# A hybrid attention and state-space layer on eight cores: the scans and the states made from them as two pieces a block apart, and the cosines' absolute value a block sooner

## The chip, the cores and the metric

The kernel runs on the 8 cores of one Trainium2 chip. Each core has TensorE (PE), VectorE (DVE), ScalarE (ACT), GpSimd (POOL) and SyncE (SP), and each engine runs its own instructions in order. The time is device microseconds of the slowest core. The kernel takes 937.97 us, the median of 2 runs (937.23 and 938.71).

## What is computed

One layer of a streaming encoder over 2048 positions of width 1024. After a normalisation and one wide projection three branches run side by side: attention with low-rank queries and keys (8 heads, causal in chunks of 64), attention with forget gates (8 heads, causal), and a diagonal complex state space (32 groups of 16 channels, 64 states each). The branches are gated, projected, merged and added to the input. The part that matters here is the state space:

```python
def s5_branch(u, lam_re, lam_im, log_dt, b_re, b_im, c_re, c_im, d_skip, w_glu, b_glu):
    ...
    mag = jnp.exp(lr * dt)
    a_re = mag * jnp.cos(li * dt)
    a_im = mag * jnp.sin(li * dt)
    ...
    _, _, x_re, x_im = lax.associative_scan(_ssm_combine, (a_re_full, a_im_full, bu_re, bu_im), axis=1)
    y = (jnp.einsum('bsgn,gcn->bsgc', x_re, c_re.astype(jnp.float32))
         - jnp.einsum('bsgn,gcn->bsgc', x_im, c_im.astype(jnp.float32)))
```

## The kernel before

Each core owns 256 of the 2048 positions as queries; keys and values of all positions are made on every core. The kernel has a front (projections, to about 540 us of the profile), the attention stage `attend` (to about 850 us) and the merge. The cores do not wait for one another.

**Attention.** `attend` walks through 16 heads, each in 6 blocks of scores (`BLOCKS`), so n runs from 0 to 95, with i, b = divmod(n, 6). Every engine has a loop over n, written out by hand; engines meet only in semaphores. For block n TensorE writes the scores transposed (`score`, L1637), ScalarE makes the exponentials (`weights`, L1777), and TensorE weighs the values two blocks later (`weigh`, L1654; LAG is 2). In blocks b = 0, 1 and 2 of head i TensorE also computes two pieces each of the scores of head i + 1 (`window`, L1607) in two banks in turn, and VectorE reduces each to its maximum (`window`, L1883). After the sixth piece it makes the negated maximum (L1888), which TensorE turns into a row in b = 3 (`row`, L1617) and VectorE copies in b = 4 (`row`, L1895). A piece can be written once the one two uses before it was reduced. In b = 2 ScalarE copies the weighed values of the head before (`copy_y`, L1783), which the first `weigh` of the next head waits for. In b = 3 TensorE turns them and in b = 4 VectorE divides them (`norm_y`, L1906 and L1908).

**The state space** is worked off between these, in 8 batches of four groups; the text calls a batch "group i", i from 0 to 7. `at_phase(n, ph)` gives the i for which block n is phase ph: n = 5 + 11 i + ph. Periods overlap: phase 11 of i is phase 0 of i + 1. The phases:

- 0, 3, 4: inputs and rows are turned on TensorE and copied by ScalarE (`turned_inputs`, `own_inputs`, `turned_rows`); at 0 VectorE rounds the angles (`whole_turns`, L1962 and L1963), then GpSimd subtracts (L1550) and they are ready
- 5: TensorE makes the blocks (`toeplitz`), ScalarE copies them (`blocks_of`, L1822) and makes the waves (`waves`): the sine (L1809), the absolute value of the angle (L1810) and, from that, the cosine (L1813). A sine needs a table of its own, loaded ahead of L1809, and the next exponential loads its own again
- 6, 7: TensorE makes the drives of the two pairs of groups (`drive_of`)
- 7, 9: VectorE turns the drives of pair 0 and pair 1 back by the waves (`turn_back`, L1932 to L1934)
- 8, 10: `scan` for pair 0 and pair 1: the sum of the drives (L1942), two scans (L1944), and five small products and sums that turn the scanned states of the core's own positions forward by the waves (L1951 to L1955), the last of which raises `x_ready`
- 12: TensorE makes the outputs (`outputs`, L1722 and L1723), which wait for the `x_ready` of both pairs; on its queue they stand behind `score` and `window` of their block and ahead of `row` and `weigh`

When the waves are ready, GpSimd makes the next group's angles (L1545) and, once TensorE's blocks are done, its rows (L1559, L1560, L1561).

VectorE's order in block n: `row` (b = 4), the reduces of `window` (b = 0, 1, 2), the gates near the end, `turn_back`, `norm_y` (b = 4), and last its `state_space(n)` with `whole_turns`, `add_skip` and `scan`. ScalarE's order: `copy_y` (b = 2), `weights(n)`, gates, `state_space(n)` with the waves last.

Of the kernel before, what the change touches and what calls it, by code (L numbers as in the profile page):

```python
# [28 lines left out]
ACT = mybir.ActivationFunctionType  # L29
# [24 lines left out]
GB = 4  # L54
# [1265 lines left out]
def attend(nc, a, keep):  # L1320
# [41 lines left out]
    def at_phase(n, ph):  # L1362

        i, rest = divmod(n - START - ph, PERIOD)
        return i if rest == 0 and 0 <= i < NB else None

    with ExitStack() as ctx:
# [34 lines left out]
        arg, whole = (m.sb(n, [P, GB, TC]) for n in ("arg", "whole"))  # L1402
        waves_ = m.sb("waves", [P, 2 * GB, TC])
        sin_t, cos_t = (waves_[:, j * GB:(j + 1) * GB, :] for j in range(2))
# [20 lines left out]
        turns_ready, whole_ready, angles, folded, waves_ready, driven, drive_used, x_ready = m.sems(  # L1425
            "turns_ready", "whole_ready", "angles", "folded", "waves_ready", "driven", "drive_used", "x_ready")
# [8 lines left out]
        with nc.Block(no_gpsimd_drain=True) as block:  # L1435
# [333 lines left out]
            def _(act):  # L1769
# [23 lines left out]
                def turned_inputs(i, j):  # L1793
                    act.wait_ge(u_turned, 2 * i + j + 1)
                    act.wait_ge(driven, 2 * i)
                    nc.scalar.activation(uT[:, 2 * j:2 * j + 2, :, :].rearrange("p g h c -> p (g h c)"), (bank_a, bank_b)[j][:, :],
                                         ACT.Copy).then_inc(u_ready, 1)

                def own_inputs(i):
# [3 lines left out]
                    src = uT[:, :, :, :].rearrange("p g h c -> p g (h c)").rearrange("p g (j c) -> p g j c", j=NCH)[:, :, :, NC_ // NCH - STEP:]  # L1803
                    nc.scalar.activation(u_own[:, :, :].rearrange("p g (j c) -> p g j c", j=NCH), src, ACT.Copy).then_inc(u_own_ready, 1)

                def waves(i):
                    act.wait_ge(angles, i + 1)
                    act.wait_ge(x_ready, 2 * i)
                    nc.scalar.activation(sin_t[:, :, :], arg[:, :, :], ACT.Sin, scale=6.283185).then_inc(waves_ready, 1)  # L1809
                    nc.scalar.activation(cos_t[:, :, :], arg[:, :, :], ACT.Abs).then_inc(folded, 1)  # L1810
                    act.wait_ge(folded, i + 1)
                    act.wait_ge(consts, SS_SET)
                    nc.scalar.activation(cos_t[:, :, :], cos_t[:, :, :], ACT.Sin, scale=-6.283185, bias=quarter[:, 0:1]).then_inc(waves_ready, 1)  # L1813
# [30 lines left out]
                def state_space(n):  # L1844
                    for ph, work in ((-1, group_inputs), (13, copy_outputs), (14, turned_outputs), (0, lambda i: turned_inputs(i, 0)),
                                     (3, lambda i: turned_inputs(i, 1)), (3, own_inputs), (4, turned_rows),
                                     (5, blocks_of), (5, waves)):
                        i = at_phase(n, ph)
                        if i is not None:
                            work(i)  # L1850
# [5 lines left out]
                for n in range(NB_ + LAG):  # L1856
                    i, b = divmod(n, PB)
# [10 lines left out]
            def _(dve):  # L1868
# [8 lines left out]
                def window(i, n):  # L1877
                    t, w = WINDOWS[n]
                    use = s_at["window", i, n]

                    r = slice(CHUNK if w == 2 * t + 1 else 0, P)
                    dve.wait_ge(s_done, use + 1)
                    v.tensor_reduce(chunk_max[r, i % 2, t, w:w + 1], s_ps[use % 2][r, :], AX.X, ALU.max).then_inc(s_out, 1)  # L1883
                    if n == len(WINDOWS) - 1:
                        dve.wait_ge(s_out, use + 1)
                        if i >= 2:
                            dve.wait_ge(row_ready, i - 1)
                        v.tensor_reduce(neg_max[:, i % 2, :], chunk_max[:, i % 2, :, :], AX.X, ALU.max, negate=True).then_inc(max_ready, 1)  # L1888

                def row(i):  # L1890
                    x = heads[i][0]
                    use = s_at["row", i, 0]
                    r = slice(dims[x], dims[x] + 1)
                    dve.wait_ge(s_done, use + 1)
                    v.tensor_copy(q_in_sb[i % KB][r, :], s_ps[use % 2][r, 0:OWN]).then_inc(s_out, 1)  # L1895
                    dve.wait_ge(s_out, use + 1)
                    dve.sem_inc(row_ready, 1)  # L1897
# [13 lines left out]
                def gate_fox():  # L1911
                    dve.wait_ge(silu_in, 16 * OT)
                    for t in range(OT):
                        tt(y_tok[:, t, WIDTH:], y_tok[:, t, WIDTH:], silu[:, t, WIDTH:2 * WIDTH], ALU.mult).then_inc(fox_gated, 1)

                def rest_of_gated(g):
                    use = s_at["gate", g, 0]
                    dve.wait_ge(gate_leads, g + 1)
                    at = (slice(None), slice(2 * g, 2 * g + 2), slice(None))
                    tt(gate_rest[at].rearrange("p e s -> p (e s)"), s_ps[use % 2][:, :],  # L1920
                       gate_lead[at].rearrange("p e s -> p (e s)").bitcast(F32), ALU.subtract).then_inc(s_out, 1)
# [4 lines left out]
                def turn_back(i, pair):  # L1926

                    bank = (bank_b, bank_a)[pair][:, :].rearrange("p (e c) -> p e c", e=2)
                    gs = slice(2 * pair, 2 * pair + 2)
                    dve.wait_ge(driven, 2 * i + pair + 1)  # L1930
                    dve.wait_ge(waves_ready, 2 * i + 2)
                    st.do(tt(drive[:, :, :], bank, cos_t[:, gs, 1:TC], ALU.mult))  # L1932
                    st.do(tt(drive2[re, :, :], bank[im], sin_t[im, gs, 1:TC], ALU.mult))
                    v.scalar_tensor_tensor(out=drive2[im, :, :], in0=bank[re], scalar=-1.0, in1=sin_t[re, gs, 1:TC],  # L1934
                                           op0=ALU.mult, op1=ALU.mult).then_inc(drive_used, 1)

                def scan(i, pair):

                    at, gs = i * GB + 2 * pair, slice(2 * pair, 2 * pair + 2)
                    dve.wait_ge(drive_used, 2 * i + pair + 1)  # L1940
                    st.join()
                    st.then(tt(drive[:, :, :], drive[:, :, :], drive2[:, :, :], ALU.add))  # L1942
                    for e in range(2):
                        st.do(v.tensor_tensor_scan(z[:, e, 1:NC_ + 1], mag8[:, at + e:at + e + 1].to_broadcast([P, NC_]),  # L1944
                                                   drive[:, e, :], 0.0, ALU.mult, ALU.add))
                    st.join()
                    if pair == 0:
                        dve.wait_ge(ss_done, i)
                    steps = own_steps(z[:, :, 0:NC_])
                    cos_own, sin_own = (own_steps(wave[:, gs, 0:NC_]) for wave in (cos_t, sin_t))  # L1950
                    st.do(tt(by_chunk(xc[:, gs, :]), steps, cos_own, ALU.mult))  # L1951
                    st.do(tt(by_chunk(xs[im, gs, :]), steps[re], sin_own[re], ALU.mult))
                    st.then(tt(by_chunk(xs[re, gs, :]), steps[im], sin_own[im], ALU.mult))
                    st.do(tt(xc[re, gs, :], xc[re, gs, :], xs[re, gs, :], ALU.subtract))
                    tt(xc[im, gs, :], xc[im, gs, :], xs[im, gs, :], ALU.add).then_inc(x_ready, 1)  # L1955
# [11 lines left out]
                    tt(k_out[:, STEP - 1, :, :], k_out[:, STEP - 1, :, :], skip[:, i * GB:(i + 1) * GB, :], ALU.add).then_inc(k_ready, 1)  # L1967

                def state_space(n):
                    for ph, work in ((0, whole_turns), (6, add_skip), *((8 + 2 * j, lambda i, j=j: scan(i, j)) for j in range(2))):  # L1970
                        i = at_phase(n, ph)
                        if i is not None:
                            work(i)
# [6 lines left out]
                for n in range(NB_ + LAG):  # L1980
                    i, b = divmod(n, PB)
                    if b == LAG + 2 and i + 1 < NH:
                        row(i + 1)
                    if i + 1 < NH:
                        for w in WIN_AT.get(b, ()):
                            window(i + 1, w)
                    if n == GATE_AT - PB:
                        gate_fox()
                    if GATE_AT < n <= GATE_AT + 2:
                        rest_of_gated(n - GATE_AT - 1)  # L1990
                    for pair in range(2):
                        if at_phase(n, 7 + 2 * pair) is not None:
                            turn_back(at_phase(n, 7 + 2 * pair), pair)
                    if b == LAG + 2 and 1 <= i < NH:
                        norm_y(i - 1)
                    state_space(n)
# [384 lines left out]
```

## Time and profile before

| what | value |
|---|---|
| median of 2 runs | 937.97 us (937.23 to 938.71) |
| the profiled execution's own time | 930.22 us |
| its span, slowest core (core 1) | 928.5 us |
| spans of the 8 cores | 902.3 to 928.5 us |
| mean granted clock of TensorE, by core | 0.948 to 0.958 of full speed |
| TensorE busy | 846.5 us (91% of the span) |
| VectorE busy | 501.4 us (54%) |
| ScalarE busy | 424.3 us (46%) |
| GpSimd busy | 202.4 us (22%) |

The profile is one execution, read on its slowest core. An engine's idle time counts only where that engine is the one that sets the end, or where the one that does waits for it. The granted clock has two levels, 0.50 (1.2 GHz) and 1.00 (2.4 GHz); a mean between them is a share of time at each.

### The profile page before, as it was taken

To read this page: it belongs to the slowest core of one execution; us is meant where nothing else is said; L and a number is where in the kernel's file an instruction comes from. 1 tells how busy PE (TensorE), PEld (TensorE's weight loads), DVE (VectorE), ACT (ScalarE), POOL (GpSimd) and SP (SyncE) were. 2 spreads that over 40 slices of the span, in tenths; PEclk is the share of its full clock that TensorE was granted. 3 is DMA by queue.
4 is the path that set the end of the run, shared out by engine and by line. 5 is a ranking of instruction groups with operands and counts; after the bars stand their busy time and mean duration, and the time that the engine had idled before them with its cause. 6 is when DMAs were issued, how large, how long until landed. Compare 5 with 4: busy or idle time off the path is not lost. (4 is left out here: it accounts for less than half of the span.)

```text
span 928.5 us, 12218 instructions; the slowest of 8 cores (902.3 to 928.5 us)
## 1 busy us (share of the span) xinstructions
PE 846.5 (91%) x4378; PEld 688.2 (74%) x4378; DVE 501.4 (54%) x1141; ACT 424.3 (46%) x709; POOL 202.4 (22%) x224
## 2 busy tenths in 40 slices
PE   4899988799999999999999969889888898887988
PEld 4677867588888888888888438677677687676866
DVE  3788877633334252534334433756745855873592
ACT  4687666533424333433344134463453554362450
POOL 3104451101101111111110125343253253400000
PEclk9999998889999999999999968898799999897999
DMA  7987999624342425242512493443445457513741
GB/s 184 315 251 206 274 259 281 187 75 100 130 134 84 137 80 137 96 136 101 157 61 81 122 226 102 101 109 79 106 84 120 88 131 228 145 24 94 270 136 46
DMA packets 66596, 131.74 MB, mean 142 GB/s; under 512 B 6072, under 2 KB 36536, under 8 KB 64584
## 3 DMA queue, kind: packets, MB, share of 16 engines
q1 hardware_dynamic: 62728, 118.46, 45.6%
q0 software_dynamic: 3808, 12.51, 4.2%
q8 instruction: 35, 0.57, 0.3%
q14 instruction: 25, 0.20, 0.1%
HBM read 96.14 MB, written 34.80 MB: 141 GB/s over the span
## 5 line engine op out<-in xcount | busy, mean ns | idle before, releaser
L1777 ACT ACTIVATE at_probs<-at_st 128x512 f32<-128x512 f32 (+1 forms) x96 | 49.5, 526 | 134.3 <-PE at_st L1637 72.2
L1883 DVE TENSOR_REDUCE at_chunk_max<-at_s 128x1 f32<-128x512 f32 x96 | 65.0, 691 | 68.8 <-PE at_s L1607 37.3
L1637 PE MATMUL at_st<-at_q,at_k 67*128 67x64 f32 (+7 forms) x512 | 101.4, 334 | 0.4 <-DVEq L1897 0.4
L1654 PE MATMUL at_o<-at_probs,at_v 128*66 128x64 f32 (+3 forms) x512 | 96.5, 325 | 4.7 <-issue 4.7
L934 POOL TENSOR_TENSOR ke_x<-key_xT,ke_x 128x1024 fp32r<-128x1024 f32 x15 | 35.9, 2393 | 271.8 <-ACT ke_x L1033 271.8
L113 PE MATMUL ow_blk<-ow_w_rest,ow_x_lead 128*128 128x512 f32 (+1 forms) x176 | 71.0, 403 | 22.6 <-DVE ow_w_rest L584 22.5
L1637 PEld LDWEIGHTS at_st<-at_q,at_k 67*128 67x128 f32 (+1 forms) x512 | 83.3, 207 | 7.1 <-DVEq L1897 1.2
L1131 DVE RECIPROCAL key_rstd<-key_rstd 128x1 f32<-128x1 f32 x16 | 2.6, 163 | 141.1 <-ACT key_rstd L1040 140.9
L1654 PEld LDWEIGHTS at_o<-at_probs,at_v 128*66 128x66 f32 x512 | 60.8, 149 | 20.2 <-issue 11.5
L475 ACT ACTIVATE ow_w_lead<-ow_w_raw,gain 128x512 fp32r<-128x512 f32 (+1 forms) x88 | 56.1, 696 | 33.4 <-DMA ow_w_raw<-in_w_own 23.0
L114 PE MATMUL ow_blk<-ow_w_lead,ow_x_lead 128*128 128x512 f32 (+1 forms) x176 | 69.3, 394 | 0.0
L584 DVE SCALAR_TENSOR_TENSOR ow_w_rest<-ow_w_raw,gain,ow_w_lead 128x512 fp32r<-128x512 f32 (+1 forms) x88 | 59.3, 735 | 18.4 <-ACT ow_w_lead L475 17.8
L115 PE MATMUL ow_blk<-ow_w_lead,ow_x_rest 128*128 128x512 f32 (+1 forms) x176 | 69.2, 393 | 0.0
L1607 PE MATMUL at_s<-at_k,at_q 67*128 67x512 f32 (+1 forms) x96 | 45.2, 528 | 18.7 <-DVE at_chunk_max L1883 9.7
L113 PEld LDWEIGHTS ow_blk<-ow_w_rest,ow_x_lead 128*128 128x128 f32 x176 | 34.4, 196 | 32.0 <-DVE ow_w_rest L584 13.3
L113 PE MATMUL ke_k<-key_rest,ke_x 128*128 128x512 f32 x120 | 48.2, 402 | 0.0
L113 PE MATMUL ke_v<-ke_v_rest,ke_x 128*128 128x512 f32 x120 | 48.0, 400 | 0.0
L113 PE MATMUL ke_u<-ke_u_rest,ke_x 128*128 128x512 f32 x120 | 48.0, 400 | 0.0
L114 PE MATMUL ke_k<-key_lead,ke_x 128*128 128x512 f32 x120 | 47.7, 398 | 0.0
L115 PE MATMUL ke_k<-key_lead,ke_x 128*128 128x512 f32 x120 | 47.5, 396 | 0.0
L115 PE MATMUL ke_v<-ke_v_lead,ke_x 128*128 128x512 f32 x120 | 47.1, 392 | 0.0
L114 PE MATMUL ke_v<-ke_v_lead,ke_x 128*128 128x512 f32 x120 | 46.9, 391 | 0.0
(412 smaller groups left out, 2007.9 us busy)
## 6 DMA issues: line engine op xcount, KB each, us to landing
ow_w_raw<-in_w_own SPq DMA_DIRECT2D x40, 512.0 KB, 7.5
w_mix<-in_w_mix SPq DMA_DIRECT2D x20, 512.0 KB, 7.0
key_xT<-in_xT SPq DMA_DIRECT2D x16, 512.0 KB, 6.8
key_tok<-in_x SPq DMA_DIRECT2D x16, 512.0 KB, 6.4
key_w<-in_w_key SPq DMA_DIRECT2D x24, 256.0 KB, 6.8
scratch_fv<-ke_fv_out SPq DMA_DIRECT2D x16, 264.0 KB, 3.6
scratch_mv<-ke_mv_out SPq DMA_DIRECT2D x16, 264.0 KB, 2.1
at_v<-scratch_fv SPq DMA_DIRECT2D x4, 1056.0 KB, 8.8
```

Of the source, the lines that this page charges most:

```text
L113: nc.tensor.matmul(out, v[0](k), w[1](k), start=first and k == 0, stop=False)
L114: nc.tensor.matmul(out, v[0](k), w[0](k), start=False, stop=False)
L115: ins = nc.tensor.matmul(out, v[1](k), w[0](k), start=False, stop=last and k == blocks - 1)
L475: nc.scalar.activation(w_lead[:, n % RING, k, 0:width], w_raw[:, n % RING, k, 0:width], ACT.Copy, scale=gain[:, row:row + 1]).then_inc(w_l ...
L584: ins = v.scalar_tensor_tensor(out=w_rest[:, n % RING, k, 0:width], in0=w_raw[:, n % RING, k, 0:width], scalar=gain[:, row:row + 1], in1=w ...
L934: pool.tensor_tensor(x_rest[:, place(t), :, :], xT[:, t % 2, :, :], x_lead[:, place(t), :, :].bitcast(F32), ALU.subtract).then_inc(x_split, 1)
L1131: nc.vector.reciprocal(rstd[:, t:t + 1], rstd[:, t:t + 1]).then_inc(rstd_ready, 1)
L1607: ins = nc.tensor.matmul(bank[:, :], q_in_sb[i % KB][0:full[x], t * P:(t + 1) * P], k_in_sb[i % KB][0:full[x], w * CH:(w + 1) * CH], start ...
L1637: ins = nc.tensor.matmul(out, k[0:f, ks].bitcast(F32), q[0:f, qs].bitcast(F32), start=True, stop=not diagonal)
L1654: ins = nc.tensor.matmul(out, values[i // 2 % 2][:, kt, i % 2, :], probs[:, n % RING, ps], start=kt == 0, stop=kt == NT - 1)
L1777: nc.scalar.activation(probs[:, n % RING, 0:cols], st_ps[n % ST][:, 0:cols], ACT.Exp).then_inc(probs_ready, 1)
L1883: v.tensor_reduce(chunk_max[r, i % 2, t, w:w + 1], s_ps[use % 2][r, :], AX.X, ALU.max).then_inc(s_out, 1)
```

## The change

On VectorE, `scan(i, pair)` keeps the sum of the drives and the two scans. The five products and sums, with the wait for `ss_done` ahead of the first pair's, become `own_states(i, pair)`, which runs a block later: at phases 9 and 11 in place of 8 and 10. In the loop it stands behind the row and the reduces of its block, and ahead of the gates, `turn_back`, `norm_y` and `state_space`.

On ScalarE the absolute value becomes `fold(i)`, at phase 4, behind `turned_rows`; it takes the waits for the angles and for the states of the group before with it. `waves(i)` keeps the two sines at phase 5.

```diff
--- before.py
+++ after.py
@@ -1803,11 +1803,15 @@
                     src = uT[:, :, :, :].rearrange("p g h c -> p g (h c)").rearrange("p g (j c) -> p g j c", j=NCH)[:, :, :, NC_ // NCH - STEP:]
                     nc.scalar.activation(u_own[:, :, :].rearrange("p g (j c) -> p g j c", j=NCH), src, ACT.Copy).then_inc(u_own_ready, 1)
 
+                def fold(i):
+                    act.wait_ge(angles, i + 1)
+                    act.wait_ge(x_ready, 2 * i)
+                    nc.scalar.activation(cos_t[:, :, :], arg[:, :, :], ACT.Abs).then_inc(folded, 1)
+
                 def waves(i):
                     act.wait_ge(angles, i + 1)
                     act.wait_ge(x_ready, 2 * i)
                     nc.scalar.activation(sin_t[:, :, :], arg[:, :, :], ACT.Sin, scale=6.283185).then_inc(waves_ready, 1)
-                    nc.scalar.activation(cos_t[:, :, :], arg[:, :, :], ACT.Abs).then_inc(folded, 1)
                     act.wait_ge(folded, i + 1)
                     act.wait_ge(consts, SS_SET)
                     nc.scalar.activation(cos_t[:, :, :], cos_t[:, :, :], ACT.Sin, scale=-6.283185, bias=quarter[:, 0:1]).then_inc(waves_ready, 1)
@@ -1844,7 +1848,7 @@
                 def state_space(n):
                     for ph, work in ((-1, group_inputs), (13, copy_outputs), (14, turned_outputs), (0, lambda i: turned_inputs(i, 0)),
                                      (3, lambda i: turned_inputs(i, 1)), (3, own_inputs), (4, turned_rows),
-                                     (5, blocks_of), (5, waves)):
+                                     (4, fold), (5, blocks_of), (5, waves)):
                         i = at_phase(n, ph)
                         if i is not None:
                             work(i)
@@ -1936,13 +1940,17 @@
 
                 def scan(i, pair):
 
-                    at, gs = i * GB + 2 * pair, slice(2 * pair, 2 * pair + 2)
+                    at = i * GB + 2 * pair
                     dve.wait_ge(drive_used, 2 * i + pair + 1)
                     st.join()
                     st.then(tt(drive[:, :, :], drive[:, :, :], drive2[:, :, :], ALU.add))
                     for e in range(2):
                         st.do(v.tensor_tensor_scan(z[:, e, 1:NC_ + 1], mag8[:, at + e:at + e + 1].to_broadcast([P, NC_]),
                                                    drive[:, e, :], 0.0, ALU.mult, ALU.add))
+
+                def own_states(i, pair):
+
+                    gs = slice(2 * pair, 2 * pair + 2)
                     st.join()
                     if pair == 0:
                         dve.wait_ge(ss_done, i)
@@ -1967,7 +1975,8 @@
                     tt(k_out[:, STEP - 1, :, :], k_out[:, STEP - 1, :, :], skip[:, i * GB:(i + 1) * GB, :], ALU.add).then_inc(k_ready, 1)
 
                 def state_space(n):
-                    for ph, work in ((0, whole_turns), (6, add_skip), *((8 + 2 * j, lambda i, j=j: scan(i, j)) for j in range(2))):
+                    for ph, work in ((0, whole_turns), (6, add_skip),
+                                     (8, lambda i: scan(i, 0)), (10, lambda i: scan(i, 1))):
                         i = at_phase(n, ph)
                         if i is not None:
                             work(i)
@@ -1984,6 +1993,9 @@
                     if i + 1 < NH:
                         for w in WIN_AT.get(b, ()):
                             window(i + 1, w)
+                    for pair in range(2):
+                        if at_phase(n, 9 + 2 * pair) is not None:
+                            own_states(at_phase(n, 9 + 2 * pair), pair)
                     if n == GATE_AT - PB:
                         gate_fox()
                     if GATE_AT < n <= GATE_AT + 2:
```

## Rows read from the trace of the kernel before

**Rows 1.** Waits of TensorE, 575 to 850 us: total us, times, longest us.

```profile
PE at_s L1607 <- DVE at_chunk_max L1883: 8.8, 6, 2.6
PE at_s L1617 <- DVE at_neg_max L1888: 8.3, 3, 3.9
PE at_b L1722 <- issue: 4.7, 2, 3.0
PE at_o L1654 <- issue: 4.7, 3, 2.8
```

**Rows 2.** Busy time by stretch: PE, PEld, DVE, ACT, POOL, PEclk, DMA share, GB/s.

```profile
593.40:600.20 6.80, 6.77 (x28) 5.72 (x28) 6.23 (x15) 1.20 (x2) 0.00 (x0) 0.50 0.01 2
661.60:671.90 10.30, 10.15 (x37) 7.39 (x38) 9.82 (x20) 1.96 (x4) 0.00 (x0) 0.50 0.40 107
...
575.00:850.00 275.00, 240.61 (x1503) 197.08 (x1501) 171.89 (x340) 129.73 (x209) 91.51 (x68) 0.91 0.43 103
```

**Rows 3.** Timeline of VectorE, group 0: start, length, instruction, [idle before, releaser].

```profile
587.26 1.80 DVE L1942 TENSOR_TENSOR at_drive<-at_drive 128x512 f32<-128x512 f32 x1
...
590.41 0.23 DVE L1951 TENSOR_TENSOR at_xc<-at_z,at_waves 128x64 f32<-128x64 f32 x1
...
591.67 1.42 DVE L1883 TENSOR_REDUCE at_chunk_max<-at_s 128x1 f32<-128x512 f32 x2
593.12 0.16 DVE L1888 TENSOR_REDUCE at_neg_max<-at_chunk_max 128x2 fp32r<-128x8 f32 x1
...
598.53 0.22 DVE L1955 TENSOR_TENSOR at_xc<-at_xc,at_xs 64x64 f32<-64x64 f32 x1
```

**Rows 4.** Timeline of TensorE, group 0.

```profile
593.43 0.66 PE L1617 MATMUL at_s<-at_ident_r,at_neg_max 128*128 128x128 f32 x2 [3.90 <-DVE at_neg_max L1888]
...
600.98 0.41 PE L1722 MATMUL at_b<-at_toep,at_u_own 128*32 128x128 f32 x2
```

**Rows 5.** Timeline of ScalarE, group 0.

```profile
577.07 0.60 ACT L1777 ACTIVATE at_probs<-at_st 128x512 f32<-128x512 f32 x1 [1.54 <-PE at_st L1639]
...
578.65 1.28 ACT L1809 ACT_TABLE_LOAD   x1
...
580.91 1.04 ACT L1810 ACTIVATE at_waves<-at_arg 128x1028 f32<-128x1028 f32 x1
581.99 1.15 ACT L1813 ACTIVATE at_waves<-at_waves,at_quarter 128x1028 f32<-128x1028 f32 x1
```

**Rows 6.** Timeline of GpSimd, group 0.

```profile
587.23 1.28 POOL L1561 TENSOR_TENSOR at_h_rows<-at_tmp 128x512 f32<-128x512 f32 x1
```

**Rows 7.** VectorE by line, 575 to 850 us: busy us, mean ns, idle before.

```profile
L1944 DVE TENSOR_TENSOR_SCAN at_z<-at_par,at_drive 128x256 f32<-128x256 f32 x32 | 25.0, 824 | 0.6
L1942 DVE TENSOR_TENSOR at_drive<-at_drive 128x512 f32<-128x512 f32 x16 | 13.3, 831 | 0.2
...
L1932 DVE TENSOR_TENSOR at_drive<-at_b,at_waves 128x512 f32<-128x512 f32 x8 | 5.5, 690 | 10.4 <-ACT at_waves L1813 10.3
```

**Rows 8.** Timeline of TensorE in groups 2, 3 and 6.

```profile
661.75 1.52 PE L1607 MATMUL at_s<-at_k,at_q 67*128 67x512 f32 x2 [2.59 <-DVE at_chunk_max L1883]
...
670.78 0.64 PE L1722 MATMUL at_b<-at_toep,at_u_own 128*32 128x128 f32 x2
...
688.80 1.83 PE L1654 MATMUL at_o<-at_probs,at_v 128*66 128x256 f32 x4 [2.84 <-issue]
...
707.04 0.64 PE L1722 MATMUL at_b<-at_toep,at_u_own 128*32 128x128 f32 x2
...
806.53 0.41 PE L1722 MATMUL at_b<-at_toep,at_u_own 128*32 128x128 f32 x2
```

**Rows 9.** Timeline of VectorE in groups 2, 3 and 6: the last state.

```profile
668.86 0.22 DVE L1955 TENSOR_TENSOR at_xc<-at_xc,at_xs 64x64 f32<-64x64 f32 x1
...
704.72 0.22 DVE L1955 TENSOR_TENSOR at_xc<-at_xc,at_xs 64x64 f32<-64x64 f32 x1
...
804.95 0.22 DVE L1955 TENSOR_TENSOR at_xc<-at_xc,at_xs 64x64 f32<-64x64 f32 x1
```

## The prediction

> **What bounds the kernel now.** I read the cores' spans first, then who made TensorE wait inside the attention stage, then the busy time and clock of a few stretches, then the timelines of VectorE, TensorE, ScalarE and GpSimd round one group of the state space. The stretch that the change touches runs from about 575 to 850 us: TensorE is busy 240.6 of its 275 us, at a mean granted clock of 0.91 [rows 2]. So the stage is TensorE's, with two losses. One is idle time: 8.8 us for the block maxima, 8.3 us for the negated maximum, 4.7 us before the outputs (L1722) and 4.7 us before a weighing (L1654) [rows 1]. The other is the clock: after the 3.90 us wait in front of 593.43 [rows 4] TensorE stood at 0.50, the 1.2 GHz level, for 6.8 us, and after the 2.59 us wait in front of 661.75 [rows 8] for 10.3 us [rows 2]. 0.09 of 275 us below full clock is about 25 us at the lower level's price, as large as the idle time. A stall of VectorE costs here up to twice its length.
>
> Why VectorE is late is seen in group 0 [rows 3]. It is busy without a hole. The sum of the drives (L1942, 587.26) takes 1.80 us, the scans follow, the state pieces run from 590.41 to 591.67, that is 1.26 us, and only then come the reduces of the next block (591.67) and the negated maximum (ending at 593.28) that releases TensorE at 593.43 [rows 3, 4]. With period 11 against 6 blocks a head each of the eight groups meets another block of its head, so each has to be looked at apart. Only two (0 and 6) have a pair of reduces and the maximum directly behind the first scan.
>
> **The change, part by part.**
>
> *The states a block later.* No instruction is added or removed on any engine; no DMA and no queue of SP or POOL is touched. On VectorE five small products (1.26 us) step behind the row and reduces of the next block, but stay ahead of that block's turn back. So the row and the reduces come 1.26 us sooner, everything from the next turn back on comes when it came, and the second pair's states come later by whatever now stands ahead of them: one row copy, or one pair of reduces (1.42 us) with its maximum (0.16 us), or nothing. What waits for these states is TensorE's outputs (L1722), with every score and weighing queued behind.
>
> *The absolute value a block sooner.* L1810 takes no time off ScalarE's total, but leaves the chain load, sine, absolute, sine: the second sine started at 581.99, and would start where the absolute did, at 580.91, so the waves are ready 1.08 us sooner [rows 5]. In the block before it is covered by ScalarE's idle time: 1.54 us before the weights of 577.07 [rows 5]. Its inputs are long there. Without that cover the exponentials of one block would be 1.04 us late, and TensorE weighs them two blocks later. Four of eight turn backs wait for the waves' end, 10.3 us in total [rows 7]; copying y out (ahead of which the two 'issue' waits of L1654 stand) is queued behind the waves too.
>
> *The collision with GpSimd.* Its four products start as the waves are ready; L1561 ran from 587.23 to 588.51, and L1942, started at 587.26, ended 0.55 us after it, 1.80 us in all [rows 3, 6]. Over the stage the means are 831 ns for L1942 and 824 ns for L1944 [rows 7]. Unhindered, the first is 0.69 (L1932, of the same size, has 690 ns in rows 7) and the second 0.68 (two from 589.06 to 590.41 in rows 3), so about 16 x 0.14 + 32 x 0.14 = 6.7 us are lost so. In group 0 VectorE's place is set by TensorE, not by the waves, and GpSimd ends 1.08 us sooner, at 587.43: about 1.1 us is saved. I take about 0.5 us each in groups 4, 5 and 6, and nothing in the four groups where both engines move by the same 1.08 us. The bounds are 0 and 6.7 us.
>
> The Trainium skill (SBUF — State Buffer, Who interferes with whom) says that a VectorE instruction with two SBUF inputs and a GpSimd instruction that reads SBUF exclude each other for a whole instruction. By that rule, as the trace has it in L1942, the state pieces would themselves be hindered where GpSimd still runs; it has ended by then, and the sum is the same.
>
> *The sum.* The marker is the start of the outputs in each group, since the end of VectorE's chain (the x states) sets it as soon as TensorE is no longer late itself.
> - Group 0: the negated maximum comes 1.26 + 1.1 = 2.4 us sooner, at 590.9, and the wait of 3.90 us shrinks to 1.5. The 7.55 us from 593.43 to the outputs at 600.98 [rows 4], 6.8 of them at half clock, would be about 4.2 at full clock, so TensorE would be there at 595.3. But the states, which ended at 598.75 [rows 3], now end at 598.75 - 1.1 + 0.4 (the row copy ahead) = 598.1. TensorE waits there about 2.8 us. Gain 2.9.
> - Group 2: outputs at 670.78 [rows 8], states done at 669.08 [rows 9]. The chain comes 1.08 sooner with the waves, and reduces and maximum (1.58) are now ahead: 669.6. Gain 1.2, with a new wait.
> - Group 3: the 2.84 us wait for copying y [rows 8] loses 1.08, and the chain hangs on TensorE from there. Outputs at 707.04, states 704.94 [rows 8, 9], plus 1.29 for the reduces now ahead, is 706.2: 0.8 more. Gain 1.9.
> - Group 6: outputs at 806.53, states 805.17 [rows 8, 9], less 0.5 for GpSimd, plus 0.4 for the row copy. Gain 1.5.
> - Groups 1, 4, 5 and 7, read in the same way: 0.5, 1.2, 0.5 and 0.2. In 1 the row waits for a maximum that comes only 0.5 sooner; in 5 and 7 no reduce stands where it would help.
>
> These are 9.9 us. Against them stand new waits of 2 to 3 us before the outputs in groups 0, 2 and 6. After the two waits above the clock stood at half for 6.8 and 10.3 us; one fall of 6.8 us costs 3.4. I take half of one: 1.7. That leaves 8 us. The profiled execution took 930.22 us against a median of 937.97; by its own time it becomes 922, and by the median **930.0 us**. The gain is read as a difference, and the merge stage behind is the same work.
>
> **The rivals.**
> 1. *The half clock goes with the waits.* For it: most waits fall under 2 us, and the wait of 3.90 us loses 2.4. If no new wait is followed by half clock and group 3 runs at full clock too, 1.7 + 1.7 come on top of the 8, and where GpSimd's collisions go in all groups another 4: 923. Against it: VectorE's chain bounds each group, whatever TensorE's clock. Over 2% (18.8 us) would need nearly all of the idle time and of the clock.
> 2. *The stalls only move.* VectorE's work between the first reduce and the last state is the same sum, and the outputs wait where the maxima did. What is left is the 1.08 us at the two 'issue' waits of L1654 and a bit of GpSimd: 1 to 3 us, 936. For it: group 1, where the maximum behind comes nearly when it came.
> 3. *The other side: the outputs' wait costs the clock.* Place: L1722 in groups 0, 2, 6 and the row of group 1. TensorE now arrives early, stands 2 to 3 us, and goes on at half clock for 6.8 to 10.3 us [rows 2], on work that ran at full clock before (from 600.2 on in group 0). Price 3.4 to 5.1 each: four of them cost 13.6 to 20 against a gain of 9.9, so 942 to 948. It decides from three falls on. Against it: GpSimd's saving makes the states no later than before in group 0.
> 4. *The absolute value needs a table of its own behind the exponentials.* A load took 1.28 us [rows 5]; two more in each group are 20.5 us of ScalarE, and the weights queued behind would be late. TensorE would feel perhaps 1 us a group, which eats the gain: 938. Against it: behind the sine L1810 started with no load of its own [rows 5].
>
> The Trainium skill (ScalarE: Activation LUTs, Table sets: the hidden batching unit) says that cheap functions, the absolute value among them, are in every set. By that rule the fourth rival costs nothing; the trace shows it only behind a sine.
>
> **How the numbers follow.** Forecast (4 to 12 us gained, 926 to 934): 0.45. Rival 1 (918 to 925): 0.15. Rival 2 (935 to 938): 0.25. Rival 3 (939 to 950): 0.11. Rival 4: 0.04. The range for 8 in 10 takes in the forecast, rival 2 and the larger part of rival 1, and the low end of rival 3: **919 to 940**; the likeliest case alone has 926 to 934. A measurement of this kernel tells about 2% from no change. Faster by over 2% means under 919.2, slower means over 956.7. So 0.07 faster, 0.90 within, 0.03 slower.
>
> **What the profile would show.** In the waits, 'at_s L1617 from at_neg_max' falls from 8.3 to about 4 us, 'at_s L1607 from at_chunk_max' from 8.8 to about 5, L1654's 4.7 to about 2.5, and L1722's 'issue' grows from 4.7 to 8 or more. VectorE's turn backs wait about 4 us less than 10.3 for the waves. The mean of L1942 falls towards 0.75 us. TensorE's mean clock in the stage rises from 0.91 to about 0.94. Wrong would be: L1722's waits above 12 us with a clock of 0.91 or less (rival 3), a table load ahead of the absolute value (rival 4), or waits that keep their sum (rival 2).

## The result and the profile after

| what | before | after |
|---|---|---|
| median of all runs | 931.16 us (26 runs) | 917.9 us (27 runs) |
| ratio of after to before | | 0.9876, 95% interval 0.9842 to 0.9910 |
| the profiled execution's own time | 930.22 us | 922.05 us |
| its span, slowest core | 928.5 us | 920.4 us |
| spans of the 8 cores | 902.3 to 928.5 us | 892.0 to 920.4 us |

1.24% is 11.5 us of 931.16. The forecast was 8 of 937.97, a ratio of 0.9915, so the direction and the place were right and the size was low. On the forecast's own base of 937.97 the measured ratio gives 926.3 us, at the near end of the forecast's 926 to 934. The profiles of the changed kernel and of e9_warm_row2 were disturbed on cores 0 to 3, so cores 4 to 7 are given beside sums over the stage, and the ratios are of undisturbed runs alone.

The waits of TensorE in the attention stage of the changed kernel (575 to 840 us, slowest core, core 0: total us, times, longest), which answer to [rows 1]:

```profile
PE at_b L1722 <- issue: 8.0, 5, 2.8
PE at_s L1607 <- DVE at_chunk_max L1887: 6.8, 7, 2.5
PE at_s L1617 <- DVE at_neg_max L1892: 5.0, 4, 1.7
PE at_a L1684 <- DVE at_drive L1938: 3.7, 3, 1.5
PE at_s L1607 <- DVE y_tok L1912: 2.6, 1, 2.6
PE at_o L1654 <- issue: 2.3, 2, 1.7
```

The maxima (now L1887 and L1892) and the copy of y (L1654) let TensorE go sooner, and the outputs (L1722) hold it longer. These six rows come to 28.4 us. The same six of before (core 1) come to 30.0 (the four of rows 1, and 2.0 and 1.5 for L1684 and y_tok). The waits hardly became less. The longest ones for the maximum became shorter: group 0's went from 3.9 to 1.4 us on every core. Group 6's, 3.8 or more before, is 1.7 on core 0 but still 2.4 to 3.0 on the seven others.

The stretches (PE, PEld, DVE, ACT and POOL busy, PEclk, DMA share, GB/s), core 4 of before, then core 4 of after:

```profile
575.00:835.00 260.00, 229.41 (x1408) 187.97 (x1407) 161.28 (x321) 121.03 (x195) 86.33 (x64) 0.89 0.42 104
```

```profile
575.00:835.00 260.00, 224.62 (x1458) 184.66 (x1458) 167.80 (x332) 125.41 (x201) 85.55 (x64) 0.97 0.46 118
```

In the same 260 us TensorE was busy for less of the time and began 50 matmuls more, at a clock of 0.97 against 0.89. On core 0 it is 0.95 over its stage (0.94 was forecast). So the clock is where most of the time came from.

To see the whole stage on all cores I measured, on each core's timeline, from the exponential of block 8 to the start of each group's outputs (L1723) and to the last division of y. These are the medians of 8 cores, in us, as steps from one group's outputs to the next. "Half clock" is the time in the stage at the 0.50 level, "idle" the time in which TensorE waited:

```
group                  0     1     2     3     4     5     6     7   to the end   stage   half clock   TensorE idle
before              30.3  35.7  35.5  36.6  34.4  30.9  34.0  30.5       9.2      277.1      49.5          32.0
after               26.5  34.0  35.2  32.9  33.4  30.4  33.5  31.1       8.3      265.3      27.3          30.0
gained               3.8   1.7   0.3   3.7   1.0   0.5   0.5  -0.6       0.9       11.8
forecast             2.9   0.5   1.2   1.9   1.2   0.5   1.5   0.2                  9.9, less 1.7 for new half clock
cores 4 to 7 alone: before 277.0 (half clock 51.2, idle 31.8), after 264.6 (15.4, 32.8)
```

From the last division to the end of the span it is 80.6 us before and 80.5 after, so nothing was gained behind the stage. Ahead of it, where the diff changes nothing, the profiled execution of the changed kernel was 4.1 us longer (the stage begins at 556.0 and at 560.1), which is why the spans differ by less than the stages do.

A microsecond at half clock does half a microsecond of work: by that estimate 22.2 less of it is worth 11.1, and 2.0 less idle is worth 2.0. Together 13.1, beside a measured 11.8. On cores 4 to 7 the same sum gives 17.9 less 1.0, so 16.9, beside a measured 12.4. So half is too dear a price. A straight line through the 72 core timelines of before, after and the seven runs below without idle matmuls gives 0.40 us of stage for each microsecond at half clock and 0.89 for each idle one, with a scatter of 0.5 us. By these prices the two gains come to 10.7 and 13.4.

Group 0 after, VectorE's timeline (start, length), to hold against [rows 3]:

```profile
588.18 0.70 DVE L1946 TENSOR_TENSOR at_drive<-at_drive 128x512 f32<-128x512 f32 x1
588.91 1.27 DVE L1948 TENSOR_TENSOR_SCAN at_z<-at_par,at_drive 128x256 f32<-128x256 f32 x2
590.10 1.39 DVE L1887 TENSOR_REDUCE at_chunk_max<-at_s 128x1 f32<-128x512 f32 x2
591.53 0.16 DVE L1892 TENSOR_REDUCE at_neg_max<-at_chunk_max 128x2 fp32r<-128x8 f32 x1
591.61 0.23 DVE L1959 TENSOR_TENSOR at_xc<-at_z,at_waves 128x64 f32<-128x64 f32 x1
...
597.07 0.42 DVE L1899 CAST at_q<-at_s 1x256 fp32r<-1x256 f32 x1
...
598.65 0.22 DVE L1963 TENSOR_TENSOR at_xc<-at_xc,at_xs 64x64 f32<-64x64 f32 x1
```

TensorE's timeline in group 0 after, to hold against [rows 4]:

```profile
591.84 0.41 PE L1617 MATMUL at_s<-at_ident_r,at_neg_max 128*128 128x128 f32 x2 [1.39 <-DVE at_neg_max L1892]
...
595.15 0.63 PE L1684 MATMUL at_a<-ident,at_u_grp 128*128 128x128 f32 x4 [0.94 <-DVE at_drive L1938]
...
598.97 0.38 PE L1722 MATMUL at_b<-at_toep,at_u_own 128*32 128x128 f32 x2 [1.67 <-issue]
```

ScalarE's waves, against [rows 5], and GpSimd's last product, against [rows 6]:

```profile
576.34 1.05 ACT L1809 ACTIVATE at_waves<-at_arg 128x1028 f32<-128x1028 f32 x1
577.98 0.60 ACT L1777 ACTIVATE at_probs<-at_st 128x512 f32<-128x512 f32 x1 [0.59 <-PE at_st L1639]
...
579.56 1.28 ACT L1814 ACT_TABLE_LOAD   x1
580.86 1.06 ACT L1814 ACTIVATE at_waves<-at_arg 128x1028 f32<-128x1028 f32 x1
581.83 1.14 ACT L1817 ACTIVATE at_waves<-at_waves,at_quarter 128x1028 f32<-128x1028 f32 x1
```

```profile
587.06 1.27 POOL L1561 TENSOR_TENSOR at_h_rows<-at_tmp 128x512 f32<-128x512 f32 x1
```

VectorE by line (busy, mean ns, idle before), against [rows 7]:

```profile
L1948 DVE TENSOR_TENSOR_SCAN at_z<-at_par,at_drive 128x256 f32<-128x256 f32 x32 | 22.2, 735 | 0.6
L1946 DVE TENSOR_TENSOR at_drive<-at_drive 128x512 f32<-128x512 f32 x16 | 13.0, 812 | 0.2
...
L1936 DVE TENSOR_TENSOR at_drive<-at_b,at_waves 128x512 f32<-128x512 f32 x8 | 5.5, 690 | 6.0 <-ACT at_waves L1817 5.9
```

TensorE in groups 2, 3 and 6, against [rows 8]:

```profile
662.73 0.66 PE L1607 MATMUL at_s<-at_k,at_q 67*128 67x512 f32 x1 [2.46 <-DVE at_chunk_max L1887]
...
667.93 0.38 PE L1722 MATMUL at_b<-at_toep,at_u_own 128*32 128x128 f32 x2 [0.61 <-issue]
...
684.32 1.05 PE L1654 MATMUL at_o<-at_probs,at_v 128*66 128x256 f32 x4 [1.75 <-issue]
...
700.64 0.61 PE L1722 MATMUL at_b<-at_toep,at_u_own 128*32 128x128 f32 x2 [0.69 <-DVE at_xc L1963]
...
798.93 0.38 PE L1722 MATMUL at_b<-at_toep,at_u_own 128*32 128x128 f32 x2 [1.24 <-issue]
```

### The profile page after: what moved, and what is told of

It is laid out like the page before. It is cut to its first block and busy times, and to the rows that moved or that the text cites. A ratio compares the mean times of both kernels' runs of the same rounds, so it can differ in the third digit from the quotient of the medians.

```text
span 920.4 us, 12226 instructions; the slowest of 8 cores (892.0 to 920.4 us)
## 1 busy us (share of the span) xinstructions
PE 845.0 (92%) x4378; PEld 687.4 (75%) x4378; DVE 498.3 (54%) x1141; ACT 423.3 (46%) x709; POOL 201.8 (22%) x224
## 5 line engine op out<-in xcount | busy, mean ns | idle before, releaser
L1887 DVE TENSOR_REDUCE at_chunk_max<-at_s 128x1 f32<-128x512 f32 x96 | 64.8, 689 | 69.5 <-PE at_s L1607 38.5
L1654 PE MATMUL at_o<-at_probs,at_v 128*66 128x64 f32 (+3 forms) x512 | 94.1, 319 | 2.3 <-issue 2.3
L1654 PEld LDWEIGHTS at_o<-at_probs,at_v 128*66 128x66 f32 x512 | 59.8, 146 | 16.9 <-issue 7.5
```

What stands on the lines that cost most here:

```text
L1654: ins = nc.tensor.matmul(out, values[i // 2 % 2][:, kt, i % 2, :], probs[:, n % RING, ps], start=kt == 0, stop=kt == NT - 1)
```

## The experiments

The theory: VectorE's chain sets when TensorE may go on, and the dear part of a wait is the half clock behind it. The rivals: the chain alone sets the time; or one of the two edits does it all. "Idle matmuls" are matmuls whose result nobody reads; one call of `keep_warm` with 4 makes four, which the profile counts as 8. "Stage", "half clock" and "idle" below are the same measures as in the table above, medians of 8 cores.

```
kernel             stage   half clock   idle   ratio to before (95% interval)
before             277.1      49.5      32.0
after              265.3      27.3      30.0   0.9876 (0.9842 to 0.9910)
e1_fold            268.0      35.8      28.5   0.9887 (0.9840 to 0.9934)
e2_split           273.5      46.1      30.5   0.9897 (0.9822 to 0.9972)
e3_pair0           266.0      27.3      30.5   0.9867 (0.9824 to 0.9910)
e4_pair1           266.6      32.5      27.9   0.9889 (0.9842 to 0.9937)
e10_fold34         271.3      41.0      29.8
e8_before_order    272.3      42.7      28.7
e7_order           267.1      27.3      29.7   0.9879 (0.9716 to 1.0041)
e5_warm_row        278.2      35.4      32.1
e9_warm_row2       272.8      30.7      27.8
e6_warm_out        263.4      15.4      25.0   0.9858 (0.9642 to 1.0074)
e11_best           262.1      13.7      23.9   0.9818 (0.9752 to 0.9883)
```

The ratios' intervals are 0.7 to 4% wide, so most of them can't be told from one another; where none is given, there was one undisturbed run. The stage tells more: it is the same program on eight cores, and the medians of before and after differ by 11.8 us while the eight cores of before lie within 8.7 (274.0 to 282.7). But each stage is read from one profiled execution, and in e1 to e4 the clock ahead of the stage was 0.95 against 0.98 in before. Differences of 2 us or less between two of these kernels are not told apart safely.

**e1_fold: the absolute value alone.** The kernel before, with

```diff
+                def fold(i):
+                    act.wait_ge(angles, i + 1)
+                    act.wait_ge(x_ready, 2 * i)
+                    nc.scalar.activation(cos_t[:, :, :], arg[:, :, :], ACT.Abs).then_inc(folded, 1)
...
-                    nc.scalar.activation(cos_t[:, :, :], arg[:, :, :], ACT.Abs).then_inc(folded, 1)
...
-                                     (5, blocks_of), (5, waves)):
+                                     (4, fold), (5, blocks_of), (5, waves)):
```

> The absolute value alone, a block sooner; the states stay with the scans. Theory A (VectorE's chain sets each group, and what a wait costs is mostly the half clock behind it): the two waits of L1654 fall from 4.7 to about 2.5 us, VectorE's waits for the waves lose about 4 us, GpSimd collides less in group 0 (1.1 us); about 4 us of the 11.5 that both edits gave, ratio near 0.995, the waits of L1617 stay near 7 us. Theory B (the two parts of the states are all that counts): no measurable difference, ratio 1.000 within 0.3%. Theory C (the edits only work together): within 1 us of before in both single runs.

Its waits of TensorE:

```profile
PE at_s L1607 <- DVE at_chunk_max L1887: 10.0, 10, 1.9
PE at_s L1617 <- DVE at_neg_max L1892: 7.6, 3, 3.9
PE at_o L1654 <- issue: 2.3, 2, 1.7
```

The rows moved as theory A said, and the size did not: 9.1 us off the stage in place of about 4. Theories B and C fall: the ratio's interval ends at 0.9934. At a half, 13.7 us less half clock are worth 6.9, at the 0.40 of above 5.5, and 3.5 us less idle time 3.1 to 3.5.

**e2_split: the states alone.** The changed kernel with the absolute value back between the sines.

```diff
                     nc.scalar.activation(sin_t[:, :, :], arg[:, :, :], ACT.Sin, scale=6.283185).then_inc(waves_ready, 1)
+                    nc.scalar.activation(cos_t[:, :, :], arg[:, :, :], ACT.Abs).then_inc(folded, 1)
...
-                                     (4, fold), (5, blocks_of), (5, waves)):
+                                     (5, blocks_of), (5, waves)):
```

> The states a block later alone; the absolute value stays between the sines. Theory A: the waits for the negated maximum fall from 8.3 to about 5.5 us (1.26 in groups 0 and 6 each), those of L1607 for the block maxima by 2 us, L1722's grow to about 7; L1654's stay at 4.7. About 6 us gained, ratio near 0.993. Theory B: the whole gain, ratio near 0.988. Theory C: within 1 us of before.

```profile
PE at_s L1617 <- DVE at_neg_max L1888: 7.1, 4, 3.3
PE at_s L1607 <- DVE at_chunk_max L1883: 7.1, 8, 1.7
PE at_b L1722 <- issue: 5.5, 3, 3.0
PE at_o L1654 <- issue: 4.7, 3, 2.8
```

3.6 us off the stage, not 6. The half clock hardly moved (49.5 to 46.1). The longest wait for a block maximum fell from 2.6 to 1.7 us, but waits of 3.3 and 3.0 us are left at L1617 and L1722. The two edits alone add up to 12.7 us, beside 11.8 for both, so within the scatter they simply add.

**e3_pair0 and e4_pair1: one pair's states late.** The changed kernel, with in e3

```diff
-                     (8, lambda i: scan(i, 0)), (10, lambda i: scan(i, 1))):
+                     (8, lambda i: scan(i, 0)), (10, lambda i: (scan(i, 1), own_states(i, 1)))):
```

and only phase 9 in the loop; e4 the other way round.

> As the changed kernel, but only the first pair's states come a block later (phase 9); the second pair's stay with their scans at phase 10. Theory A: the reduces and the maximum behind the first scan are what released TensorE in groups 0, 1, 2 and 6, so this holds nearly all of the gain, and the outputs wait less (the second states are not behind a row or reduces): ratio near 0.988, L1722's waits near 5 us against 8. Rival: the second pair's place matters as much, ratio near 0.994.

> As the changed kernel, but only the second pair's states come a block later (phase 11); the first pair's stay with their scans at phase 8. Theory A: the second scan is followed by reduces in groups 2, 3 and 4 only, where the outputs wait for these very states: no more than the absolute value alone gives, ratio near 0.995. Rival: ratio near 0.990, with L1607's waits below those of the first pair's run.

Over the absolute value alone (268.0) the first pair's place gives 2.0 us, the second's 1.4, both together 2.7. The first pair's is the larger figure, as theory A had it, but the two are not told apart. The ratio near 0.995 that theory A gave for e4 missed: it measured 0.9889, the same as the absolute value alone, whose worth had been taken too low.

**e10_fold34: the absolute value sooner in groups 3 and 4 alone.**

```diff
                 def fold(i):
+                    if i not in (3, 4):
+                        return
```

and in the other groups it stays between the sines; the states stay with the scans.

> The absolute value a block sooner in groups 3 and 4 alone, where the copy of y is queued behind the waves and TensorE waits for it; the states stay. All eight groups gave 9.1 us. Theory A (the copies of y and the half clock behind them gave about 4.3 us, in the steps between the outputs of groups 2 and 4; the rest came from the collisions and the waves): stage 4 to 5 us shorter than before, L1654's waits at 2.3 us. Rival (the copies of y are slack): 1 us or less.

```profile
PE at_s L1617 <- DVE at_neg_max L1896: 8.3, 3, 3.9
PE at_o L1654 <- issue: 2.5, 3, 1.7
```

5.8 us off the stage (5.9 on cores 4 to 7), a little over the 4 to 5 expected, in one run. Idle time before L1654 fell by 2.2 us. Two groups give nearly two thirds of the 9.1. This points to the copy of y, which sits behind the waves on ScalarE, but doesn't isolate it: the waves of both groups come sooner too, and VectorE waits 1.1 us less for them.

**e8_before_order: GpSimd's rows behind the subtraction, in the kernel before.**

```diff
                     angles_of(i)
-                    drive_rows(i)
                     less_whole(i)
+                    drive_rows(i)
```

> The kernel before with that order of GpSimd's alone. Its collisions cost about 7 us of VectorE's time. If the absolute value's step gave most of its 8.8 us by moving GpSimd out of the scans, this gives as much or more, stage 6 to 10 us shorter. Rival: the 1.08 us at the copy of y and at the waves themselves gave it, and this gives 3 us or less.

VectorE by line:

```profile
L1944 DVE TENSOR_TENSOR_SCAN at_z<-at_par,at_drive 128x256 f32<-128x256 f32 x32 | 20.4, 679 | 0.6
L1942 DVE TENSOR_TENSOR at_drive<-at_drive 128x512 f32<-128x512 f32 x16 | 11.0, 687 | 0.2
```

824 and 831 ns in [rows 7] have become 679 and 687, so the lengthening was GpSimd's doing. By what each sum takes over 690 and each scan over 680 ns, the collisions went from 7.2 us to 0.5, and the stage is 4.8 shorter. That lies between the two expectations. In e1_fold they only fell to 5.1, so they can't have given most of its 9.1.

The Trainium skill (SBUF — State Buffer, Who interferes with whom) has VectorE instructions with two SBUF inputs and GpSimd instructions that read SBUF wait for each other for whole instructions. This run agrees for L1942 (1.80 us in rows 3, 687 ns here), and shows lengthening by GpSimd for the scan too (824 ns to 679).

**e7_order: the same order in the changed kernel.**

> The changed kernel with GpSimd making its rows (L1559 to L1561 in the kernel before) behind the subtraction of the whole turns instead of ahead of it, so they no longer run beside VectorE's scans. If the collisions (about 5 us of lengthened sums and scans) are on the path: their sum falls below 1 us and the stage is 2 to 4 us shorter, ratio near 0.984. Rival: they lie in VectorE's slack, or TensorE now waits for the rows at phases 4 and 5: the same or slower by 1 to 3 us.

Collisions went to 0.6 us, and the stage is 1.8 us longer than the changed kernel's (2.5 on cores 4 to 7). TensorE's timeline (core 1) has the reason, in group 5:

```profile
727.62 0.61 PE L1700 MATMUL at_a<-at_ca,at_h_rows 128*16 128x128 f32 x4 [1.54 <-POOLq L1562]
```

The rows now come late, and the step to group 5's outputs grew from 30.4 to 33.8. That is the rival's wait for the rows; the freed time was paid back there.

**e5_warm_row: idle matmuls in the two longest waits, behind the bank's own wait.** The kernel before, with

```diff
                     bank = s_bank(("row", i, 0))
+                    if i in (3, 14):
+                        keep_warm(nc, bank, ident, 4)
                     pe.wait_ge(max_ready, i + 1)
```

> The kernel before with four idle matmuls put into the two longest waits (the rows of groups 0 and 6, 3.9 us each); VectorE's chain is untouched, so the maximum comes when it came. Theory A (a wait costs most through the half clock behind it): the waits of L1617 fall from 8.3 to about 2 us with the idle matmuls in their place, the half clock behind them goes, and the stage is 3 to 6 us shorter although no work was taken away. Rival (the chain of VectorE alone sets the time): the stage is as long as before within 1 us, since the outputs wait for the states instead.

TensorE in group 0 (core 7):

```profile
594.08 5.13 PE L122 MATMUL at_s<-ident 128*128 128x512 f32 x8 [2.88 <-DVE at_chunk_max L1885]
598.65 0.73 PE L1619 MATMUL at_s<-at_ident_r,at_neg_max 128*128 128x128 f32 x2
```

This run does not test the theory. The bank itself is only free once the block maxima are reduced, so the idle matmuls waited 2.88 us too and ran behind the wait, 5.13 us long. Half clock fell by 14.1 us (worth 6 to 7) and the idle matmuls cost as much or more: 278.2.

**e9_warm_row2: the same into a bank that is free.**

```diff
                 def row(i):
+                    if i in (3, 14):
+                        pe.wait_ge(drive_used, 1 if i == 3 else 13)
+                        keep_warm(nc, bank_b, ident, 4)
                     bank = s_bank(("row", i, 0))
```

> Again the kernel before with four idle matmuls in the rows of groups 0 and 6, this time into the bank of the outputs (free since the first turn back) and ahead of the wait for the row's own bank. No work is taken away, VectorE's chain is untouched. Theory A (the half clock behind the wait is part of its price): L1617's waits fall from 8.3 to about 2 us, its half clock goes, and the outputs of groups 0 and 6 come about 2 us sooner each (until the states hold them): stage 2 to 5 us shorter than the 277.1 of before. Rival (VectorE alone sets it): stage within 1 us of before.

TensorE in group 0 (core 0):

```profile
588.79 3.68 PE L122 MATMUL at_b<-ident 128*128 128x512 f32 x8
592.85 0.41 PE L1620 MATMUL at_s<-at_ident_r,at_neg_max 128*128 128x128 f32 x2 [0.38 <-DVE at_neg_max L1891]
...
598.27 0.38 PE L1725 MATMUL at_b<-at_toep,at_u_own 128*32 128x128 f32 x2 [1.05 <-issue]
```

The stretch from the row to the outputs, here and in the kernel before:

```profile
592.85:598.30 5.45, 4.40 (x35) 3.88 (x36) 5.13 (x12) 1.47 (x3) 0.00 (x0) 1.00 0.00 0
```

```profile
593.43:601.00 7.57, 7.57 (x35) 6.41 (x35) 6.96 (x16) 1.20 (x2) 0.00 (x0) 0.55 0.01 2
```

No work was removed, eight idle matmuls were added (7.3 us in both groups together), and the stage is 4.3 us shorter (5.7 on cores 4 to 7). The same 35 matmuls take 4.40 us at a clock of 1.00 and 7.57 at 0.55, and from the row to the outputs it is 5.42 us (592.85 to 598.27) against 7.55 in [rows 4]. This shows that the clock behind a wait is a price of its own, and the rival of the chain alone falls.

**e6_warm_out: idle matmuls before the outputs of the changed kernel.**

```diff
                     pe.wait_ge(drive_used, 2 * i + 1)
+                    if i in (0, 5, 6, 7):
+                        keep_warm(nc, bank_b, ident, 3 if i == 7 else 2)
                     pe.wait_ge(x_ready, 2 * (i + 1))
```

> The changed kernel with two or three idle matmuls before the outputs' wait for the states in groups 0, 5, 6 and 7, where its longest waits of L1722 stand. Theory A: about half of its remaining half clock behind those waits goes, 1 to 4 us off the stage, ratio near 0.985. Rival: the matmuls cost their own time (0.7 us each) where TensorE comes late, and the stage is the same or 1 to 2 us longer.

Half clock 27.3 to 15.4, stage 1.9 us shorter (1.4 on cores 4 to 7), which is at the edge of what the stage can tell. The interval of its ratio is too wide to say anything.

**e11_best: both aids together.** e6_warm_out, and GpSimd's new order for i = 3 and 7 only.

> The changed kernel with the idle matmuls before the outputs' wait in groups 0, 5, 6 and 7, and GpSimd's rows behind the subtraction where they were not late (the rows of groups 3 and 7, made beside the scans of groups 2 and 6). Theory A: collisions near 2 us against 4.8, half clock below 20 us against 27, the stage 3 to 4 us shorter than the changed kernel's 265.3; ratio to before near 0.983. Rival: GpSimd's rows come late in one of them and eat it: stage 264 or more.

```profile
PE at_s L1611 <- DVE at_chunk_max L1893: 5.6, 6, 1.8
PE at_s L1621 <- DVE at_neg_max L1898: 4.8, 4, 1.5
PE at_o L1658 <- issue: 2.3, 2, 1.8
PE at_b L1728 <- issue: 1.5, 2, 0.8
```

Collisions 1.8 us, half clock 13.7, stage 262.1, ratio 0.9818. It is 3.2 us shorter in the stage than the changed kernel (1.9 on cores 4 to 7); the intervals of the two ratios overlap.

## Why the prediction was right, and where it was not

- **What bounds the kernel: right.** The 11.8 us came out of the attention stage, and from VectorE's and ScalarE's hold on TensorE there. That the clock matters as much as the idle time was said at the start; in the sum it then stands only as a loss, beside group 0's stretch at full clock.
- **Group 0: right to 0.1 us.** Its chain on core 0 runs 0.91 later than in the profile of before (the reduces of block 13 start at 586.97 against 586.06). Less that, the negated maximum ends at 590.8 (590.9 forecast), the states at 598.0 (598.1), the outputs start at 598.06 against 600.98: 2.9. The wait of 3.90 became 1.39 (1.5 forecast). The new wait before the outputs was 1.67, not 2.8, since TensorE was held 0.94 us at the inputs of the next group (L1684, waiting for the turn back) first, a wait that I did not have.
- **The absolute value: mechanism right, size wrong.** The waves took 1.08 us less, L1654's waits fell to 2.3 (about 2.5 forecast), VectorE's wait for the waves by 4.4 (about 4). I gave group 3 a gain of 1.9, of which 1.08 for the copy of y, and it gained 3.7: the 2.84 us wait there was followed by half clock, and at 1.75 (row 684.32) the matmuls behind it run at the full rate (1.05 us for what took 1.83 in rows 8). Alone, this edit gives 9.1 us, beside 11.8 for both.
- **The clock term: wrong in sign.** This is the step that failed: "I take half of one: 1.7" as a loss from the new waits. The new waits before the outputs came (8.0 us and 0.7, forecast 8 or more), but on core 0 they are 1.67, 0.61, 0.69 and 1.24 us in groups 0, 2, 3 and 6, not 2 to 3. Some half clock did follow them: 3.4 us behind group 0's wait on three of eight cores. In sum there was 22.2 us less of it, where the prediction counted a loss. The rest of the miss is in the groups' own gains: 11.8 in place of 9.9, from groups 1 and 3 above all (1.7 for 0.5, 3.7 for 1.9). Rival 1, at 0.15, had the mechanism. It put the gain at 15 us and the forecast at 8; the measured 11.5 lies midway. That the number stayed in the forecast's range is in part luck: group 1's and group 3's surplus and the clock on one side, groups 2 and 6 on the other.
- **Groups 2 and 6: too high.** 1.2 and 1.5 forecast, 0.3 and 0.5 measured. In group 2 the wait of 2.59 us did not go but moved on by a block (2.46 at 662.73), as the second rival describes: the reduces behind the first states came sooner and those behind the turn back when they came before. In group 6 the wait for the maximum, taken to go as in group 0, stayed at 2.4 to 3.0 us on seven cores.
- **GpSimd: half right.** Group 0's collision went (1.1 us), group 5's too (0.5), and group 4's shrank by 0.7. Group 6 kept its own. Group 1's shrank by 0.7 and group 3's grew by 0.6, where I had said nothing would change. The mean of L1942 (now L1946) only fell from 831 to 812 ns (0.75 us forecast), that of L1944 (now L1948) from 824 to 735. The total went from 7.2 to 4.8 us.
- **Rivals 3 and 4 did not come.** There was less half clock in sum, and the absolute value ran at 576.34 behind a copy with no load of its own. The Trainium skill (ScalarE: Activation LUTs, Table sets: the hidden batching unit) puts such cheap functions into every set, and the trace agrees: 36 table loads before and after.

Still open: how the single groups' clock falls depend on where in time a wait stands. On core 7 of the changed kernel waits of 2.6, 2.6 and 2.8 us (for y_tok, the maximum of group 6 and the outputs of group 7) were followed by none, while group 3's outputs, behind a wait of 0.7 us, met it on four of eight cores. So the length of a wait is not the whole cause, and on cores 4 to 7 15.4 us of half clock are left against 27.3 over all. No run separates the two.

## What to carry to other kernels

Price a wait of TensorE by its length and by the work behind it that runs at half clock; here a microsecond at half clock cost about 0.4 us of the stage. When a chain on another engine can't be shortened, splitting it so that the wait falls apart into short ones can pay (3.6 us here, in e2_split), and so can a few idle matmuls in the wait, if they go into a bank that is truly free and are shorter together than the wait. Look for small things queued behind a long function on ScalarE: moving one activation of 1.04 us out of the way in two groups of eight took 5.8 us off the stage, against 3.6 for the whole reordering of VectorE.

## What was not expected

- With TensorE's idle time unchanged (31.8 to 32.8 us on cores 4 to 7) the stage became 12.4 us shorter, with the granted clock at half for 15.4 us in place of 51.2.
- Eight matmuls whose result nobody reads made the stage of the kernel before 4.3 us shorter.
- A scan of 256 columns takes 679 ns alone and up to 1.7 us beside GpSimd's products; moving them apart went with a stage 4.8 us shorter before the change, and was worth less than its side effect after it.
